# Six projection phases take their first two slabs block by block, over four products at once

**Profiler page.** One profiled execution on the slowest core, in us unless ns is written; L12 is line 12 of the kernel. 1 busy time (PEld: TensorE's weight loads), 2 busy tenths in 40 slices (PEclk: granted clock), 3 DMA queues, 4 the chain that ended last, 5 costly groups with the idle time before them and its releaser, 6 DMA issues.

```text
span 1920.9 us, 32505 instructions
## 1 busy us (share of the span) xinstructions
PE 1718.7 (89%) x13057; PEld 1626.9 (85%) x13057; DVE 1059.1 (55%) x1327; ACT 836.6 (44%) x1242; POOL 281.1 (15%) x343
## 2 busy tenths in 40 slices
PE   5986888889879999897579999799999989979998
PEld 5975888879879998794479999799999579979998
DVE  5862555545458864533358864544545465554444
ACT  6651233244446644542246644443434235644332
POOL 0000443410003320000003320222000000101210
PEclk9985799999989999896689999899999999998999
DMA  5540110115325544450025536354553343353553
GB/s 219 175 152 16 47 44 7 43 45 197 135 88 175 168 143 160 155 175 22 19 91 174 174 128 201 123 192 156 166 202 132 110 176 121 131 185 131 188 164 132
DMA packets 41565, 252.81 MB, mean 132 GB/s; under 512 B 4524, under 2 KB 6688, under 8 KB 19472
## 3 DMA queue, kind: packets, MB, share of 16 engines
q1 hardware_dynamic: 37376, 233.13, 35.3%
q0 software_dynamic: 4112, 18.61, 3.1%
HBM read 250.55 MB, written 1.17 MB: 131 GB/s over the span
## 4 chain that ended last, share of the span: by engine, by line
PE 80%; DVE 11%; ACT 5%; issue 2%; DMA 1%; POOL 0%; DVEq 0%; SPq 0%; ACTq 0%; POOLq 0%
PE bank L389 20%; PE bank L390 20%; PE bank L391 20%; PE bank L393 2%; ACT w_hi L280 2%; PE bank L1054 2%; PE bank L529 2%; DVE w_lo L283 2%; PE bank L1062 2%; PE bank L1065 2%; PE bank L477 1%; DVE a L490 1%; DVE rs L484 1%; PE bank L1325 1%; PE bank L1336 1%
## 5 line engine op out<-in xcount | busy, mean ns | idle before, releaser
L389 PE MATMUL bank<-work_r,w_hi 128*128 128x272 f32 (+1 forms) x3376 | 973.9, 288 | 62.4 <-DVE work_r L428 51.6
L390 PE MATMUL bank<-work_r,w_hi 128*128 128x272 f32 (+1 forms) x3376 | 968.3, 287 | 0.0
L391 PE MATMUL bank<-work_r,w_lo 128*128 128x272 f32 (+1 forms) x3376 | 965.7, 286 | 0.0
L283 DVE TENSOR_TENSOR w_lo<-ring,w_hi 128x2048 fp32r<-128x2048 f32 (+2 forms) x233 | 487.3, 2093 | 544.0 <-ACT w_hi L280 543.8
L389 PEld LDWEIGHTS bank<-work_r,w_hi 128*128 128x128 f32 x3376 | 646.2, 191 | 68.1 <-issue 50.4
L280 ACT ACTIVATE w_hi<-ring 128x2048 fp32r<-128x2048 f32 (+2 forms) x233 | 408.5, 1754 | 553.0 <-PE bank L391 550.2
L391 PEld LDWEIGHTS bank<-work_r,w_lo 128*128 128x128 f32 x3376 | 646.3, 191 | 0.0
L390 PEld LDWEIGHTS bank<-work_r,w_hi 128*128 128x128 f32 x3376 | 644.9, 191 | 0.4
L1214 DVE SCALAR_TENSOR_TENSOR work<-work,params_sb 128x272 f32<-128x272 f32 x176 | 122.5, 734 | 5.9
L1224 POOL TENSOR_TENSOR work<-work 128x272 f32<-128x272 f32 x44 | 44.9, 1021 | 352.2 <-ACT work L1198 352.2
L477 PE MATMUL bank<-sq,consts_sb 128*128 128x272 f32 (+1 forms) x186 | 55.4, 455 | 33.7 <-ACT sq L457 22.4
(11 more groups left out here) (371 smaller groups left out, 1742.1 us busy)
## 6 DMA issues: line engine op xcount, KB each, us to landing
ring<-in_stream SPq DMA_DIRECT2D x166, 1024.0 KB, 4.9
ring<-in_stream SPq DMA_DIRECT2D x64, 704.0 KB, 4.0
ring<-in_stream SPq DMA_DIRECT2D x10, 768.0 KB, 4.3
work<-rows_scratch POOLq DMA_DIRECT2D x4, 1632.0 KB, 8.0
work<-rows_scratch POOLq DMA_DIRECT2D x4, 544.0 KB, 9.2
work<-rows_scratch_o POOLq DMA_DIRECT2D x1, 2176.0 KB, 8.7
ring<-in_stream SPq DMA_DIRECT2D x3, 512.0 KB, 3.6
work<-rows_scratch_m POOLq DMA_DIRECT2D x1, 1088.0 KB, 7.0
```

What stands on the lines that cost most here:

```text
L283: eng.tensor_tensor(w_lo[:, slot, 0:size], raw_w, w_hi[:, slot, 0:size].bitcast(F32), ALU.subtract).then_inc(lo_done, 1)
L389: pe.matmul(out, w_hi[:, slot, at:at + P], hi, start=first, stop=False)
L390: pe.matmul(out, w_hi[:, slot, at:at + P], lo, start=False, stop=False)
L391: mm = pe.matmul(out, w_lo[:, slot, at:at + P], hi, start=False, stop=last)
```

**Old kernel.**

- median of three runs: 1923.68 us (1913.3 to 1924.5)
- the profiled execution: 1922.57 us, span 1920.9 us
- mean granted TensorE clock: 0.935 of full
- TensorE matmul busy: 1718.7 us, 89% of the span
- VectorE, ScalarE busy: 1059.1 us (55%), 836.6 us (44%)
- chain that ended last: TensorE 80%, VectorE 11%, ScalarE 5%

**Computes.**

```python
def rms_norm(x, w):
    y = x * lax.rsqrt(jnp.mean(x * x, -1, keepdims=True) + RMS_EPS)
    return y * w
# first block, layer 0 (gated delta net) and layer 1 (mLSTM)
proj = rms_norm(hs, norm_w[i, 0]) @ w_in              # "gdn_qkv" (32 x 128 features), "ml_in" (24 x 128)
...
u = causal_depthwise_conv(rms_norm(hs, norm_w[i, 2]) @ w_up, conv_w) + conv_b   # "up0", "up1" (44 x 128)
f = (silu(u[..., :FFN_DIM]) * u[..., FFN_DIM:]) @ w_down
...
# second block
g, u = split(rmsnorm(x, ffn1_norm) @ w_gu)            # "up2"; the same with ffn2_norm: "up3" (44 x 128)
x = x + 0.5 * ((silu(g) * u) @ w_down)
```

**Change tried.**

`stream_pe` gets `lead`. The first `lead` slabs of a phase are then taken with the block outermost: TensorE waits for those slabs' splits, and for block k does the three matmuls of each of their four products, in four banks, before it goes on to block k+1. `product_done` is raised four times in the last block. The loop behind it starts at slab 2. Six phases get lead=2. `after_block` and `after_lead` are passed by nobody. The split norm output of the first block moves to word 17408 of the work area with 384 words from block to block (272 of them used) in place of 272, and `zs`, a buffer of the gdn_z phase that would overlap it, moves into `sq`.

```diff
-A_AT = 18748
+A_STEP = 384
+A_AT = 17408
 A2_AT = 18944
...
-        def stream_pe(pe, name, x, n, between=None):
+        def stream_pe(pe, name, x, n, between=None, lead=0, after_block=None, after_lead=None):
...
-            turns, done = 0 if between is not None else ph.slabs // ph.turn, 0
+            if lead:
+                for j in range(lead):
+                    pe.wait_ge(lo_done, SPLIT_AT[ph.slab0 + j] + 1)
+                for k in range(kb):
+                    for p in range(lead * ph.parts):
+                        b = ph.product0 + p
+                        if k == 0:
+                            pe.wait_ge(bank_free[b % BANKS], b // BANKS + 1)
+                        hi, lo = x(0, k)
+                        slot, at = (SPLIT_AT[ph.slab0] + p // ph.parts) % SPLIT_SLOTS, (p % ph.parts * kb + k) * P
+                        out = ps[b % BANKS][:, 0:n]
+                        pe.matmul(out, w_hi[:, slot, at:at + P], hi, start=(k == 0), stop=False)
+                        pe.matmul(out, w_hi[:, slot, at:at + P], lo, start=False, stop=False)
+                        mm = pe.matmul(out, w_lo[:, slot, at:at + P], hi, start=False, stop=(k == kb - 1))
+                        if k == kb - 1:
+                            mm.then_inc(product_done, 1)
+                    if after_block is not None:
+                        after_block(k)
+                if after_lead is not None:
+                    after_lead()
+            turns, done = 0 if between is not None else (ph.slabs - lead) // ph.turn, lead
             if turns >= 2:
                 with pe.Fori(0, turns) as i:
-                    for j in range(ph.turn):
+                    for j in range(lead, lead + ph.turn):
                         slab(j, i, True)
-                done = turns * ph.turn
+                done += turns * ph.turn
...
-        A_HI, A_LO = (area(A_AT + i * DB * T, DB, T, of=work_r) for i in range(2))
+        A_HI, A_LO = (area(A_AT + i * DB * A_STEP, DB, A_STEP, of=work_r) for i in range(2))
...
-        zs = area(8704 + 32 * T, 4, T)
+        zs = sqw[:, 0:4 * T].rearrange("p (a b) -> p a b", b=T)
...
-            stream_pe(pe, "gdn_qkv", a_parts(0, T), T)
+            stream_pe(pe, "gdn_qkv", a_parts(0, T), T, lead=2)
...
-                    stream_pe(pe, "ml_in", a_parts(4, T), T)
+                    stream_pe(pe, "ml_in", a_parts(4, T), T, lead=2)
...
-                stream_pe(pe, f"up{layer}", a_parts(3 + 3 * layer, T), T)
+                stream_pe(pe, f"up{layer}", a_parts(3 + 3 * layer, T), T, lead=2)
...
-            stream_pe(pe, "up2", a2_parts(7), SEQ)
+            stream_pe(pe, "up2", a2_parts(7), SEQ, lead=2)
...
-            stream_pe(pe, "up3", a2_parts(10), SEQ)
+            stream_pe(pe, "up3", a2_parts(10), SEQ, lead=2)
```

**Estimate beforehand.** It took TensorE as the bound, one matmul every 0.125 us. New waits of 15.2 us in four up phases, 2.2 in gdn_qkv and 2.9 in ml_in sum to 20.3 us, giving 1943 us, between 1934 and 1955.

**Outcome.** Run time went up by 1.3%.

The changed kernel takes 1946.43 us, median of four runs (1944.58 to 1949.36), against 1923.26 us for the kernel before. The ratio is 1.0127, 95% interval 1.0098 to 1.0156: 23 us or 1.3% slower. The profiled execution took 1944.58 us with a span of 1942.8 us, 21.9 us above that of before. In the changed kernel L408 to L410 are the three matmuls of the lead, L390 to L392 those behind it, L281 and L284 the split of a slab, and L449 is the low half of a block of the norm's output.

A forecast was written before the change was run, and what follows sets the result against it.

The forecast's parts named there:

- No gain at the front: Start of each phase: splits take 0.36 us a block, three matmuls 0.375 us, so turning the loops round gains about nothing.
- The new wait: End of the lead: TensorE idles 3.8 us for slab 2's split; 15.2 us over four up phases, more in gdn_qkv and ml_in.
- The 2.2 us of gdn_qkv: End of the lead in gdn_qkv: about 2.2 us more, as slab 2 was already 2.1 us late there.
- The clock: Behind the new idle times: the clock may fall, up to 2 us a phase more; not in the sum.
- the upper end: Whole kernel: 1955 us, reached if the clock falls in the new idle times.
- The layout: Pitch of 384 words in the norm's output, and the place of zs: move no work, counted as nothing.
- the way to end lower: Matmuls over the norm's output 2% quicker over some 500 us: 10 us back, 1934 us; within 1% had chance 0.45.
- Its strongest form: Matmuls over the norm's output 5% quicker: 1919 us; faster by over 1% had chance 0.03.

**Why the prediction was right, and where two of its steps missed.**

**The main cause.** The change makes the kernel slower because the lead (the first two slabs of a phase, taken block by block together) releases slab 0 only six matmuls ahead of its own end. Weights are split into two places, so slab 2 can be split only then, and TensorE waits 3.7 us for it in five phases and 4.5 us in gdn_qkv; behind each wait it runs at half its clock for a while, about 2 us more. With one slab in the lead in place of two, and all else kept, the kernel took 1910.97 us in place of 1946.43.

**No gain at the front: right.** It was said that TensorE never waits for a second block of the norm's output, as a block is split every 0.36 us and three matmuls take 0.375 us or more. The wait for the first block is 6.7 us in up0 with either order, and over the four up phases 26.1 us before and 26.9 us after. No wait for a second block shows in either.

**The new wait: right in place and size.** It was put at 3.8 us in each of four up phases, with 2.2 us more in gdn_qkv and 2.9 us more in ml_in. The trace after has 3.7 us in each up phase, 4.5 us in gdn_qkv (2.1 before) and 3.7 us in ml_in (0.9 before): 20.0 us more against a sum of 20.3. The 2.2 us of gdn_qkv stood without their working; 3.8 less the 2.1 us of before would be 1.7, and 2.4 was measured. Missed in the sum: the lead waits for the splits of both slabs, which makes gdn_qkv wait another 1.7 us at its start.

**The clock: the first step that missed.** Its falls behind the new waits were left out of the sum, and named only as what might carry the time to the upper end, at up to 2 us a phase. They came in all six phases, and cost 12 us there, 2 us a phase: in up0 the granted clock is 0.50 (1.2 GHz) from 577 to 580 us, and 15 matmuls lie there in place of 26. With the wait filled by eight matmuls that nobody needs, the clock stayed at 1.00 (2.4 GHz), and the kernel took 1929.72 us, 13 us less than with the wait idle. The Trainium skill, TensorE: Matmul & The Clock Gate, in the section Part 1: The HAM clock gate, says that throttled is the default state and that activity releases it; by that rule work without use keeps the clock up as well as useful work, and the trace agrees.

**The layout: the second step that missed.** It was said that 384 words from block to block move no work, and nothing was counted for them. They move no work, but matmuls over the moved buffer start every 0.1234 us in place of 0.1255. With the layout alone the kernel took 1911.31 us, ratio 0.9932 (0.9908 to 0.9956), and the trace shows 7.9 us in the five phases concerned. The case was named, as the way to end lower, with 2% and 10 us (1.7% and 7.9 us were measured), but without counting it in. Its strongest form, 5% and 1919 us, was called the way to faster; it would still have been within 1% of the time before.

**Why the total was still near.** Against the kernel with the new layout alone, the profile of the full change shows each of the six phases 3.7 to 7.0 us longer, 32.4 us together, and the later start of gdn_qkv makes it 34 us: 21.7 us of waits, and 12 us of slow matmuls behind them. Less 7.9 us for the layout that is 26 us; the measured difference is 23 us, and 21.9 us between the two profiles. The last 4 us of that have a place in the traces: up2 ran at 0.1178 us a matmul in the profile before, at 0.1138 in that of the full change and at 0.1134 in that of the layout alone, and was 4.4 us longer before than with the layout alone. 26 less 4.4 is 21.6 us. The buffers of up2 didn't move, and no run ties its pace to the change (below). That the sum of 20 us came so near was in part luck: it left out 12 us of slow clock and 1.7 us of a wait on one side and 7.9 us of layout on the other. The place and size of the waits were not luck.

**What to carry to other kernels.**

A change of order over work that shares a small pool of buffers must be read at its far end as well: ask when the first buffer is released in the new order, and what stands behind that release. Here a split chain of 4.2 us with only two places needs more than six matmuls of cover, and taking one slab at a time block by block leaves it 6 us. To the wait itself add what the clock does behind it: here a 3.7 us pause cost about another 2 us.

**What the runs showed of the hardware that was not expected.**

- The distance between the blocks of a matmul's right-hand operand changed its pace: 272 columns of fp32r at full clock start every 0.1255 us with 272 words from block to block (base 48 bytes behind a multiple of 64), 0.1261 with 272 words and an even base (a multiple of 64 bytes), 0.1234 with 384 words and an even base, and 0.1234 to 0.1250 with 384 words and a base 48 bytes behind a multiple of 64. The first holds in ten phases of two profiles, the third in 19 phases of 20 in four profiles, the second and the last in the five phases of one profile each. It isn't quite a matter of layout alone: in the twentieth, up1 with one slab in the lead, it was 0.1267 us, though the layout was that of the change. Why stays open.
- The two up phases with 256 columns ran near one of two paces, 0.1134 or 0.1178 us a matmul, with the same layout of their buffers: up2 had 0.1178 in the kernel before, 0.1138 in the full change and 0.1134 with the layout alone, and up3 had 0.1134 in those three and 0.1178 with one slab in the lead. On 1056 matmuls that is 4.6 us. It may be one part of the spread from run to run (the kernel before: 1912.12 to 1927.45 us over 19 runs), but no kernel has two profiles that would show it. What decides it stays open.
- Pauses of 3.7 us (4.5 in gdn_qkv) brought the granted clock to half in all six phases, in five of them by the end of the pause or within 0.3 us of it, and in up2 1.5 us after TensorE had gone on. The pauses of 0.9 and 2.1 us at the same places in the kernel before did not.
